# Gating of the recurrent heads on ScalarE and GpSimd, row sums of the head norm copied by ScalarE

### What is the reference?

```
q = silu(z_q);  f = lb + (1 - lb) * sigmoid(z_f);  k = 1 - f;  v = z_i
S_t = diag(f_t) S_{t-1} + k_t v_t^T;   o_t = S_t^T q_t            # chunkwise
o = o * rsqrt(mean(o * o, over the head's 128 channels) + RMS_EPS)
o = o * hgrn_norm_w * silu(z_og)                                  # the gating
```

### What was edited?

The gating was one operation on VectorE: output in bank 7, times the norm weight of the channel, times the gate. It becomes two: ScalarE copies bank 7 to SBUF with the weight as its scale (`scaled`, after the squares), and GpSimd multiplies that by the gate in place. A new semaphore `t0` tells that bank 7 has been read; `t1` still tells that the gated output is there. The copy of the row sums with the epsilon added goes from VectorE to the start of ScalarE's next iteration, with the epsilon in a column EPSC as the bias.

```diff
@@ outs (TensorE)
                 if i:
-                    e.wait_ge(s["t1"], i)
+                    e.wait_ge(s["t0"], i)
                     e.wait_ge(s["os"], i)
@@ ScalarE
+            def scaled(i):
+                h, t = HJ[i]
+                c0, n = TILES[t]
+                if i == 0:
+                    e.wait_ge(s["ug"], 2)
+                    e.wait_ge(s["ua"], 2)
+                if i >= 10:
+                    e.wait_ge(s["y"], i - 9)
+                e.activation(out=T1[h % 2][:, c0:c0 + n], in_=PS[7][:, :n], func=AF.Copy, scale=NW2[:, h:h + 1]).then_inc(s["t0"], 1)
+
+            def row_sums(i):
+                h, t = HJ[i]
+                nt = TILES[t][1] // 128
+                e.wait_ge(s["rs"], i + 1)
+                e.activation(out=RS[h % 2][:, 4 * t:4 * t + nt], in_=PS[4][:, 256:256 + nt], func=AF.Identity, bias=EPSC).then_inc(s["rsc"], 1)
...
-            for it in range(NJ + 2):
+            for it in range(NJ + 3):
                 i = it
+                if 0 <= it - 3 < NJ:
+                    row_sums(it - 3)
                 if 0 <= it - 2 < NJ:
                     state_copies(it - 2)
...
                 if 0 <= it - 2 < NJ:
                     squares(it - 2)
+                    scaled(it - 2)
@@ VectorE
-            def gated(i):
-                h, t = HJ[i]
-                c0, n = TILES[t]
-                e.wait_ge(s["os"], i + 1)
-                e.wait_ge(s["sg"], i + 1)
...
-                STT(T1[h % 2][:, c0:c0 + n], PS[7][:, :n], NW2[:, h:h + 1], SG[i % 3][:, :n], ALU.mult, ALU.mult).then_inc(s["t1"], 1)
-
-            def row_sums(i):
...
-                TS(RS[h % 2][:, 4 * t:4 * t + nt], PS[4][:, 256:256 + nt], 128.0 * RMS_EPS, None, ALU.add).then_inc(s["rsc"], 1)
...
                 if 0 <= it - 2 < NJ:
-                    gated(it - 2)
-                    row_sums(it - 2)
                     if isS[it - 2]:
                         root[0] = rsqrt_head(HJ[it - 2][0])
@@ GpSimd
+            def gated(i):
+                h, t = HJ[i]
+                c0, n = TILES[t]
+                e.wait_ge(s["t0"], i + 1)
+                e.wait_ge(s["sg"], i + 1)
+                e.tensor_tensor(out=T1[h % 2][:, c0:c0 + n], in0=T1[h % 2][:, c0:c0 + n], in1=SG[i % 3][:, :n], op=ALU.mult).then_inc(s["t1"], 1)
+
             for i in range(NJ):
...
                         e.tensor_copy(out=wslot(w), in_=STG[stg_slot[w]]).then_inc(s["cast"], 1)
+                if i >= 2:
+                    gated(i - 2)
+            gated(NJ - 2)
+            gated(NJ - 1)
```

More of the change, by code:

```diff
@@ L194, in build_nc @@
         C0, C1, NW2 = CO[:, 0:8], CO[:, 8:16], CO[:, 16:24]
+        EPSC = CO[:, 48:49]
         TMP8, GS, BS = CO[:, 24:32], CO[:, 32:40], CO[:, 40:48]
@@ L519, in half @@
                     mm8(PS[bg][:, :n], v3(u[:, 1024:2048], 8), 0, UT, c0, n, s["mg"])
-            e.wait_ge(s["setup"], 5)
+            e.wait_ge(s["setup"], 6)
             e.wait_ge(s["sct"], 1)
@@ L982, in states @@
                         STT(S0[:, g * 4:(g + 1) * 4, :], v3(PS[5 + g % 2][:, :], 4), C1[:, h:h + 1], S0[:, g * 4:(g + 1) * 4, :], ALU.mult, ALU.add).then_inc(s["sa"], 1)
-            def gated(i):
-                h, t = HJ[i]
-                c0, n = TILES[t]
-                e.wait_ge(s["os"], i + 1)
-                e.wait_ge(s["sg"], i + 1)
-                if i == 0:
-                    e.wait_ge(s["ua"], 2)
-                    e.wait_ge(s["ug"], 2)
-                STT(T1[h % 2][:, c0:c0 + n], PS[7][:, :n], NW2[:, h:h + 1], SG[i % 3][:, :n], ALU.mult, ALU.mult).then_inc(s["t1"], 1)
-            def row_sums(i):
-                h, t = HJ[i]
-                nt = TILES[t][1] // 128
-                e.wait_ge(s["rs"], i + 1)
-                TS(RS[h % 2][:, 4 * t:4 * t + nt], PS[4][:, 256:256 + nt], 128.0 * RMS_EPS, None, ALU.add).then_inc(s["rsc"], 1)
             def rsqrt_head(h):
@@ L1052, in _ @@
             m.then_inc(s["setup"], 1)
+            e.memset(EPSC, 128.0 * RMS_EPS).then_inc(s["setup"], 1)
             e.wait_ge(s["sml"], 16)
```

### What did one profiled run look like?

How to read it: one execution, slowest core, us unless ns; L and a number is a source line. 1 busy time by engine, 2 the same in 40 slices (tenths; PEclk the granted TensorE clock), 3 DMA queues, 4 the chain that set the end, 5 groups by cost and what they waited for, 6 DMA issues and landing times.

```text
span 1437.0 us, 26719 instructions; the slowest of 8 cores (1406.7 to 1437.0 us)
## 1 busy us (share of the span) xinstructions
PE 1226.7 (85%) x8920; PEld 655.5 (46%) x8920; DVE 697.8 (49%) x1487; ACT 578.4 (40%) x926; POOL 223.9 (16%) x184
## 2 busy tenths in 40 slices
PE   1468788788788789999998886999999999899993
PEld 0235455555455434444453434454444444444453
DVE  0357887888788677112222666532221221134455
ACT  4434554454454343223234654533232223523333
POOL 0243323323333200311221121200000000000000
PEclk9989999999999778888999998999999999999995
DMA  9963354254243397311226333342212114613212
GB/s 273 322 207 87 95 177 120 81 158 147 66 147 113 112 26 34 95 52 52 81 89 218 134 131 120 117 146 77 86 60 88 41 42 134 225 60 118 74 60 74
DMA packets 80228, 163.07 MB, mean 113 GB/s; under 512 B 19808, under 2 KB 42464, under 8 KB 70368
## 3 DMA queue, kind: packets, MB, share of 16 engines
q1 hardware_dynamic: 80096, 161.36, 38.3%
HBM read 134.09 MB, written 27.26 MB: 112 GB/s over the span
## 4 chain that ended last, share of the span: by engine, by line
PE 69%; DVE 11%; issue 9%; DMA 5%; ACT 4%; DVEq 1%; POOL 1%; SPq 0%; ACTq 0%; POOLq 0%
PE PS L388 51%; PE PS L654 10%; DVE arena L887 4%; DVE arena L886 4%; DMA arena<-xT 2%; PE PS L561 2%; DVE arena L943 2%; DMA arena<-wada 2%; DMA arena<-wd 1%; PE PS L608 1%; ACT arena L676 1%; PE PS L482 1%; PE PS L599 1%; PE PS L431 0%; ACT arena L839 0%
## 5 line engine op out<-in xcount | busy, mean ns | idle before, releaser
L388 PE MATMUL PS<-arena 128*128 128x512 bf16 (+1 forms) x4320 | 881.9, 364 | 60.1 <-DVE arena L886 19.6
L388 PEld LDWEIGHTS PS<-arena 128*128 128x128 bf16 x4320 | 394.7, 102 | 484.6 <-issue 182.1
L886 DVE TENSOR_TENSOR arena<-arena,PS 128x512 bf16<-128x512 f32 (+3 forms) x230 | 174.4, 763 | 245.1 <-PE PS L388 226.0
L887 DVE SCALAR_TENSOR_TENSOR arena<-arena,PS 128x128 f32<-128x128 f32 (+1 forms) x336 | 136.4, 408 | 206.4 <-ACT arena L807 112.8
L887 DVE SCALAR_TENSOR_TENSOR arena<-PS,arena 128x512 f32<-128x512 f32 (+2 forms) x146 | 98.5, 685 | 167.6 <-PE PS L654 108.4
L654 PE MATMUL PS<-arena 128*128 128x512 bf16 (+1 forms) x880 | 175.0, 359 | 1.2 <-DVE arena L886 0.7
L854 ACT ACTIVATE arena<-PS 128x512 f32<-128x512 f32 (+1 forms) x110 | 58.4, 532 | 213.6 <-PE PS L388 213.6
L676 ACT ACTIVATE arena<-arena 128x2048 bf16<-128x2048 f32 (+2 forms) x68 | 117.0, 1727 | 34.8 <-DMA arena<-wd 12.3
L654 PEld LDWEIGHTS PS<-arena 128*128 128x128 bf16 x880 | 80.6, 102 | 80.4 <-issue 5.7
L807 ACT ACTIVATE arena<-PS 128x512 f32<-128x512 f32 (+1 forms) x80 | 42.5, 533 | 158.3 <-PE PS L388 154.5
L839 ACT ACTIVATE arena<-arena 128x512 bf16<-128x512 f32 (+1 forms) x80 | 44.8, 560 | 140.6 <-DVE arena L887 119.2
(11 more groups left out here) (75 smaller groups left out, 823.3 us busy)
## 6 DMA issues: line engine op xcount, KB each, us to landing
arena<-wada SPq DMA_DIRECT2D x24, 1024.0 KB, 8.1
arena<-wgu SPq DMA_DIRECT2D x22, 1024.0 KB, 5.9
arena<-win SPq DMA_DIRECT2D x18, 1024.0 KB, 9.5
arena<-xT SPq DMA_DIRECT2D x8, 2048.0 KB, 21.4
arena<-wd SPq DMA_DIRECT2D x16, 704.0 KB, 4.5
nhs<-arena SPq DMA_DIRECT2D x8, 1024.0 KB, 5.6
arena<-wmb SPq DMA_DIRECT2D x8, 1024.0 KB, 4.9
x1s<-arena SPq DMA_DIRECT2D x4, 2048.0 KB, 8.2
```

The lines of the kernel that those rows point to most:

```text
L388: i = e.matmul(out, lhsT=wv[:, k, col:col + 128], rhs=act[:, k, c0:c0 + n], start=k == 0, stop=k == kc - 1)
L886: TT = lambda out, in0, in1, op: e.tensor_tensor(out=out, in0=in0, in1=in1, op=op)
L887: STT = lambda out, in0, sc, in1, op0, op1: e.scalar_tensor_tensor(out=out, in0=in0, scalar=sc, in1=in1, op0=op0, op1=op1)
```

### How long did it take before?

| | |
|---|---|
| median of the runs | 1442.21 us (lowest 1441.03) |
| profiled execution, its own time | 1438.5 us |
| its span on the slowest core | 1437.0 us |
| TensorE, VectorE, ScalarE, GpSimd busy, share of the span | 85%, 49%, 40%, 16% |
| the same from 200 to 300 us, in the mixer stage | 82%, 84%, 48%, 32% |
| one head in the mixer stage | about 51.3 us (the scan of the first tile starts at 275.97 and 327.04 us, in the chain that ended last) |

### Faster or slower?

The edit cost 1.3% of the run time.

The changed kernel takes 1458.65 us (median of four runs, 1453.21 to 1464.06) against 1441.62 us before: a ratio of 1.0129, 95% interval 1.0076 to 1.0182. It is 1.3% slower, and the interval lies wholly above 1. The loss does not hang on the cores whose clock was lower: cores with a granted clock of 0.936 or more over the span took 1406.7 and 1412.1 us before (two cores of the profile) and 1419.4 to 1429.3 us after (fourteen cores, median 1424.1), about 15 us more, while the slowest cores, which set the times, were at 0.928 in the profile before and at 0.903 to 0.921 after. The profiled execution spans 1457.9 us on its slowest core, core 3, as in the profile before (1437.0 us).

The account below looks back on a forecast made before the run. The mixer stage was taken as bound by TensorE and VectorE waiting for each other. A gain of 2.5 us less 0.7 us a head, 14 us over eight heads, plus 1 us at the ends, gave 1442 less 15: 1427 us, between 1408 and 1443.

Parts of the forecast that it names:

- the sum of 2.5 us gained less 0.7 us returned a head: Eight-head mixer stage: net gain of 1.8 us a head, 14 us over eight heads.
- The hold-up: GpSimd's new 1.2 us product, right behind the state product, can hold up VectorE's scan of the next head.
- Returned: 0.7 us a head given back, with ScalarE's second eviction ahead of the value eviction and GpSimd's new product named.
- Gained: At the key transposes, TensorE's next step moves up by some 2.5 us a head rather than 3.9.
- The wait for the row sums: TensorE before the key transposes, waiting for VectorE's copy: 3.9 us a head, 31 us over eight; claimed to go.
- VectorE's saved time: VectorE loses 0.74 us of gating and 0.16 us of copying in each prompt tile, about 4 us a head.
- The strongest way to the other side: Each of 40 gating products holds VectorE up 1.2 us: 48 us against 31 us removed, 1459 us; over 2% slower 0.06.
- ScalarE's part: ScalarE gets a second eviction of about 0.6 us ahead of the value eviction, on which GpSimd's sample-tile state product hangs.

### Why was the prediction wrong?

It said 1427 us, between 1408 and 1443, a gain of 15 us; the change costs 17 us (1441.62 to 1458.65 us, ratio 1.0129), outside the range.

**The main cause.** In the sample tile GpSimd scales the 16 sample states (the state product, 3.64 us). Right behind it in its queue now stands the gating product of the third prompt tile, at the very point where VectorE makes the two scans of the next head and TensorE waits for VectorE before it can go on with the sample states. The product and the scan do not run together: the second scan took 2.22 us instead of 1.19. TensorE's wait for the sample states grew from 2.1 to 2.5 us (five of six heads) to 4.2 to 4.5 us, partly because of this 1.0 us, partly because TensorE now came there earlier (in one head its first sample matmuls start 4.38 us after the start of the state product, before 5.29). Behind the longer wait its granted clock over 8 us was 0.57 to 0.60 in four heads and 0.79 in two. With this one product moved behind GpSimd's first product of the next head, all work done, the kernel came to 0.9985 of the kernel before (0.9963 to 1.0008); with this one product cut to 8 columns, to 0.9982 (0.9961 to 1.0003). From one state product to the next a head on core 3 takes 52.2 to 55.0 us after and 51.2 to 52.7 us with the product moved. In the two heads in which the clock is 0.79 in both kernels the difference is 1.0 to 1.1 us, the scan; in the four at 0.57 to 0.60 it is 2.2 to 3.8 us, the scan and, as the rows suggest, a clock that fell further.

The Trainium skill, SBUF — State Buffer, under "Who interferes with whom", says that a VectorE instruction with two SBUF inputs contends with a GpSimd instruction that reads SBUF, because its second input comes through a read interface that both share, and that the shared port pair is an exclusive lock. The trace agrees: the second scan, with two SBUF inputs, ended 1.08 us after the product did, and alone it takes 1.19 us.

**The step that failed is the sum of 2.5 us gained less 0.7 us returned a head.** The hold-up itself was named ("right behind the state product the new one can hold up the scan of the next head, which is on the chain"). But 0.7 us was far too little for what is returned, above all because TensorE's clock was put at nothing, and 2.5 us was too much for what is gained.

- Returned: from the state product to the first scan of the next head's second tile it took 14.59 us before (325.34 to 339.93), and after 17.25 us in one head (284.89 to 302.14) and 18.40 us in another (231.39 to 249.79): 2.7 to 3.8 us. With the product moved it took 16.2 us, so about 1.6 us of this is not the product's: TensorE waits 3.2 to 3.5 us for the sample states there, its clock falls to 0.79, and the next eight matmuls take 3.3 to 3.5 us instead of 1.90. The product adds 1.0 us of scan, and a further 1.1 us or more where the clock fell to 0.57 to 0.60. The kernel before already showed such a price: behind TensorE's wait of 3.5 us for the row sums eight matmuls took 2.97 us, at a granted clock of 0.67 in a stretch of 3.6 us, and behind its wait of 2.5 us for the sample states 1.90 us at 1.00.
- Gained: from the scan of the fourth prompt tile to the next state product the head took 17.26 and 17.61 us before, 15.96 and 15.85 us after: 1.3 to 1.8 us, not 2.5. The wait for the row sums did not vanish. It fell from 19.3 us to 10.9 us in 260 us, because ScalarE comes to them only behind a cast of 1.90 us. This gain and the 1.6 us of clock that come without the product about cancel, which is why moving the product brings the kernel back to the time before and no further.
- Sum over the seven heads between the first and the eighth state product on core 3: 362.6 us before, 374.1 after, 1.6 us a head or 11.5 us, where the forecast had a gain of 1.8 us a head. The profiled span of that core grew by 20.9 us; 5.6 us of it lie ahead of the first state product and 3.8 us behind the eighth, in stretches that the forecast left as they were. Those two were not traced to a cause, and the cores of one profile lie as far apart: 115.0 to 120.0 us ahead and 930.0 to 956.4 us behind in the kernel before.

**VectorE's saved time bought nothing that shows.** The prediction counted about 4 us a head taken from VectorE. With GpSimd's products narrowed to 8 columns in all tiles, which takes the gating's cost from VectorE and nearly all of it from GpSimd, the kernel stood at 0.9974 (0.9953 to 0.9996), no better than with the gating left on VectorE and only the row sums moved (0.9958, 0.9933 to 0.9983). VectorE came to the first scan earlier and spent the time in it: 4.09 us long instead of 2.77, and ending 1.08 us after the state product in both. No kernel had the scaled copy on ScalarE alone, so what that copy may cost stands in this comparison too.

**The strongest way to the other side had the time right by luck and the mechanism wrong.** It gave 1459 us by all 40 gating products holding VectorE up. The products do hold it up in other tiles: VectorE's two-input operations on 17 elements took 618 ns on average instead of 367, and 367 again with all products narrowed. But this lay off the path. With only the one product of each head narrowed the ratio was 0.9982, with all of them 0.9974, the same within the intervals.

**ScalarE's part was right in its price.** The scaled copy took 689 ns (0.6 us forecast), and with both of ScalarE's new operations in place and the one product moved the kernel took no longer than before. But seven heads took 359.8 to 361.5 us on the eight cores there, and 350.3 to 357.0 us with the row sums alone moved: taking the gating off VectorE costs something even with the product out of the way. What it is was not traced.

### What carries over to other kernels?

An operation moved to GpSimd has to be placed, not only priced: read in the timeline what VectorE does while it will run, above all behind another long GpSimd instruction on which VectorE is already waiting. Before counting work taken from a busy engine, look whether that engine's time at the point on the path is set by its own work or by another engine's end. A wait of TensorE is priced with the matmuls behind it: compare the duration and the granted clock of the same matmuls behind shorter and longer waits in the trace of the kernel at hand, and then whole heads, since time lost in one stretch can be made up in the next.

### What did the runs show of the hardware that was not expected?

- Holding up goes both ways, and a small product is held like a large one: GpSimd's product of 8 columns took 1.12 us behind the state product, where it ended with VectorE's first scan, and 0.20 us in other tiles.
- The length of TensorE's wait did not settle the clock over the next 8 us. On core 3, from the second to the seventh head, it was 1.00 behind four waits of 2.1 to 2.5 us in the kernel before and 0.79 behind a fifth of 2.25 us; with the row sums alone moved it was 1.00 behind one wait of 1.97 us and 0.79 behind another. It was 0.79 behind 3.2 to 3.5 us with the product moved, and 0.57 to 0.79 behind 4.2 to 4.5 us in the changed kernel. With the gate projection put into the wait it was 1.00 behind a rest of 2.40 to 2.46 us and 0.58 to 0.60 behind one of 2.65 to 2.66 us.
